# Attention 0 of a hybrid block spread over four earlier tiles, one pair of heads a tile, its results kept in memory; SiLU in tile 7

**Trace summary.** One profiled execution on the slowest core, in us unless ns is written; L12 is line 12 of the kernel. 1 busy time (PEld: TensorE's weight loads), 2 busy tenths in 40 slices (PEclk: granted clock), 3 DMA queues, 4 the chain that ended last, 5 costly groups with the idle time before them and its releaser, 6 DMA issues.

```text
span 2934.2 us, 46921 instructions; the slowest of 8 cores (2914.9 to 2934.2 us)
## 1 busy us (share of the span) xinstructions
PE 2773.7 (95%) x12760; PEld 1265.7 (43%) x12760; DVE 1477.4 (50%) x2413; ACT 1782.2 (61%) x2950; POOL 337.4 (11%) x489
## 2 busy tenths in 40 slices
PE   7899999999999997988989999999999999999997
PEld 3344444444444443433434444444444444444443
DVE  4345656565556657567557625425325325414442
ACT  2235767576666756458568575674784885886321
POOL 1101213030302031042032000000000000000000
PEclk9999999999999999999999999999999999999998
DMA  9996667576666765765755745446346246325674
GB/s 172 206 275 177 193 177 201 156 227 176 205 194 177 203 178 158 211 191 162 230 150 158 226 118 179 148 126 205 102 128 206 83 116 185 104 78 145 196 213 143
DMA packets 181287, 504.52 MB, mean 172 GB/s; under 512 B 24268, under 2 KB 24460, under 8 KB 179448
## 3 DMA queue, kind: packets, MB, share of 16 engines
q1 hardware_dynamic: 153840, 399.62, 44.8%
q0 software_dynamic: 26624, 100.85, 15.3%
q10 hardware_dynamic: 576, 1.05, 0.1%
HBM read 450.33 MB, written 112.72 MB: 192 GB/s over the span
## 4 chain that ended last, share of the span: by engine, by line
PE 73%; DMA 7%; DVE 6%; ACT 6%; issue 6%; POOL 1%; ACTq 0%; DVEq 0%; SPq 0%; POOLq 0%
PE ps L1239 27%; PE ps L1254 18%; PE ps L1210 8%; PE ps L1219 7%; PE ps L1264 6%; PE ps L1337 4%; DMA AR<-gu 2%; DMA AR<-dn 2%; PE ps L1180 1%; PE ps L1312 1%; DMA AR<-h 1%; ACT AR L1540 1%; DVE AR L1702 1%; ACT AR L1421 1%; ACT L1540 1%
## 5 line engine op out<-in xcount | busy, mean ns | idle before, releaser
L1239 PE MATMUL ps<-AR 128*128 128x512 bf16 x5632 | 1365.3, 381 | 47.9 <-DVE AR L1903 16.5
L1239 PEld LDWEIGHTS ps<-AR 128*128 128x128 bf16 x5632 | 547.6, 98 | 696.1 <-issue 88.6
L1421 ACT ACTIVATE AR<-ps 128x512 bf16<-128x512 f32 (+3 forms) x1152 | 623.4, 565 | 182.1 <-PE ps L1210 147.0
L1254 PE MATMUL ps<-AR 128*128 128x512 bf16 x2816 | 710.4, 383 | 12.2 <-DMA AR<-dn1b 5.7
L1210 PE MATMUL ps<-AR 96*128 96x512 bf16 (+4 forms) x1152 | 421.9, 366 | 48.5 <-ACT AR L1421 29.9
L1219 PE MATMUL ps<-AR 128*96 128x512 bf16 (+6 forms) x1152 | 419.9, 364 | 2.3 <-DVE AR L1865 2.0
L1254 PEld LDWEIGHTS ps<-AR 128*128 128x128 bf16 x2816 | 275.4, 98 | 333.2 <-issue 29.6
L1903 DVE SCALAR_TENSOR_TENSOR AR<-AR,ps 128x512 f32<-128x512 f32 x198 | 135.9, 686 | 388.9 <-ACT AR L1542 388.0
L1376 ACT ACTIVATE AR<-ps 128x512 f32<-128x512 f32 x192 | 113.8, 593 | 227.1 <-PE ps L1254 117.4
L1542 ACT ACTIVATE AR<-ps 128x512 f32<-128x512 f32 x198 | 117.9, 596 | 195.1 <-PE ps L1239 186.9
L1899 DVE TENSOR_TENSOR AR<-AR,ps 128x512 bf16<-128x512 f32 x154 | 105.4, 686 | 258.2 <-ACT AR L1540 147.4
(11 more groups left out here) (150 smaller groups left out, 2248.1 us busy)
## 6 DMA issues: line engine op xcount, KB each, us to landing
AR<-gu2b SPq DMA_DIRECT2D x176, 512.0 KB, 4.1
AR<-gu1b SPq DMA_DIRECT2D x132, 512.0 KB, 4.5
AR<-dn2b SPq DMA_DIRECT2D x128, 352.0 KB, 3.1
AR<-dn1b SPq DMA_DIRECT2D x112, 352.0 KB, 3.9
h<-AR SPq DMA_DIRECT2D x128, 256.0 KB, 4.6
AR<-h SPq DMA_DIRECT2D x128, 256.0 KB, 4.5
AR<-xT SPq DMA_DIRECT2D x116, 256.0 KB, 5.9
AR<-woutb SPq DMA_DIRECT2D x32, 512.0 KB, 4.1
```

Of the source, the lines that this page charges most:

```text
L1239: ins = e.matmul(ps, lhsT=Wv[:, o:o + 128], rhs=XN[kc], start=kc == 0, stop=kc == 7)
L1254: ins = e.matmul(ps, lhsT=Wv[:, o:o + 128], rhs=HID[j], start=j == 0, stop=j == 21)
L1421: e.activation(out=pt(a, t)[:, qlo:T], in_=ps[:, qlo:T], func=AF.Exp, scale=SCALE).then_inc(s_p, 1)
```

**Timings so far.**

| | us |
|---|---|
| median of 3 runs | 2940.94 |
| lowest, highest | 2940.13, 2945.54 |
| profiled execution | 2935.76 |
| its span, slowest core (0) | 2934.2 |
| spans of the 8 cores | 2914.9 to 2934.2 |
| PE busy | 2773.7 (95%) |
| ScalarE (ACT) busy | 1782.2 (61%) |
| VectorE (DVE) busy | 1477.4 (50%) |
| share of PE in the chain that ended last | 73% |

**Reference program.**

```python
def rms_norm(x, g): return x * lax.rsqrt(mean(x * x) + EPS) * g
def swiglu(x, w_gate, w_up, w_down):
    return (jax.nn.silu(x @ w_gate) * (x @ w_up)) @ w_down

def hybrid_mixer(h, ...):            # h: (8, 4096, 1024)
    proj = h @ w_in                  # lru_x | lru_gate | q_latent | kv_latent | rotary key
    y_lru = rg_lru(conv(x_lru)) * gelu(gate)                 # width 512
    y_mla = mla(q_lat, kv_lat, k_rope_raw, positions, ...)   # 8 heads, 96 wide keys, 64 wide values
    return concatenate([y_lru, y_mla]) @ w_out

mask = key_chunk <= q_chunk          # chunks of 64; softmax over the keys that are left

f = swiglu(rms_norm(h, g1), ...)     # D_FF 2816
h = h + 0.5 * rms_norm(f, g1_post)
m = hybrid_mixer(rms_norm(h, gm), ...)
h = h + rms_norm(m, gm_post)
f = swiglu(rms_norm(h, g2), ...)
h = h + 0.5 * rms_norm(f, g2_post)
```

**Patch.** Attention 0 leaves tile 7. Its four pairs of heads run in slots 24 to 28 (down units) of tiles 3, 4, 5 and 6, 11 steps each (8 steps and the lag). Before each, GpSimd loads one pair's keys, queries and values in slot 12; in slot 3 of the next tile it stores the pair's results to `YMd`, and all four are loaded again in tile 7 ahead of the output projection, which stays in slot 12. Attention 0 takes the narrow form of normalising (32 rows, two multiplications a head) in place of the 64-row one. TG becomes 8: tile 7 gates with SiLU and one VectorE pass. Attention 1 runs in slots 1 to 11 of tile 8 in place of 3 to 11, and its first loads are issued in slot 25 of tile 7. The latent weights are loaded again once and not twice. Two of tile 7's weight conversions on GpSimd move to other slots.

```diff
--- before.py
+++ after.py
@@ -44,7 +44,7 @@
 WRITE_BACK = (0, 8, 9, 11, 12, 13, 15, 5, 6, 7, 18, 19, 20, 21, 10, 1, 4, 14, 16, 17, 2, 3)
 INPUT_STEP = 7
 STORE_STEP = 16
-CONVERT = [(n, s) for n in range(2, NT) for s in (2, 9, 20, 25, 28)] + [(NT, s) for s in (6, 10, 17, 20)]
+CONVERT = [(n, s) for n in range(2, NT - 1) for s in (2, 9, 20, 25, 28)] + [(NT - 1, s) for s in (2, 6, 14, 17, 20)] + [(NT, s) for s in (6, 10, 17, 20)]
 DOWN_SLOT = (0, 1, 2, 3, 4, 5, 6, 0, 1, 2, 3, 4, 0, 1, 2, 3)
 MIXER_WEIGHTS = {1: ("lat", 0), 8: ("lru", 0), 14: ("q", 0), 18: ("lru", 1), 20: ("kv", 0), 22: ("lru", 2), 25: ("lru", 3)}
 WEIGHT_ORDER = [MIXER_WEIGHTS[s] for s in sorted(MIXER_WEIGHTS)]
@@ -139,11 +139,32 @@
     return 12 if n in LATE else 8
 
 
+EARLY = (3, 4, 5, 6)
+EARLY_SLOTS = (24, 25, 26, 27, 28)
+PAIR = 8 + LAG
+
+
+def score_step(a, t):
+
+    if a == 0:
+        return 8 * (t // PAIR) + t % PAIR if t % PAIR < 8 else None
+    return t if t < 32 * (a + 1) else None
+
+
+def value_step(a, t):
+
+    if a == 0:
+        return 8 * (t // PAIR) + t % PAIR - LAG if t % PAIR >= LAG else None
+    return t - LAG if t >= LAG else None
+
+
 def attention_slots(a):
 
     n = a + 7
-    if a < 2:
-        return [(n, s) for s in range(3, 12)]
+    if a == 0:
+        return [(n, s) for n in EARLY for s in EARLY_SLOTS]
+    if a == 1:
+        return [(n, s) for s in range(1, 12)]
     if a == 2:
         return [(n - 1, s) for s in (28, 29)] + [(n, s) for s in range(8)]
     return [(n - 1, s) for s in range(22 if a == 3 else 18, 30)] + [(n, s) for s in range(8)]
@@ -154,6 +175,11 @@
     out = {}
     for a in range(NT):
         slots = attention_slots(a)
+        if a == 0:
+            m = len(EARLY_SLOTS)
+            for k, slot in enumerate(slots):
+                out[slot] = (0, PAIR * (k // m) + PAIR * (k % m) // m, PAIR * (k // m) + PAIR * (k % m + 1) // m)
+            continue
         weight = [10 if a == 2 and s >= 22 else 22 if s >= 22 else 16 for _, s in slots]
         total = 32 * (a + 1) + LAG
         done = 0
@@ -165,7 +191,7 @@
 
 
 ATT = attention_steps()
-TG = NT - 1
+TG = NT
 
 
 def key_units(a):
...
@@ -223,17 +249,17 @@
 def unit_loads():
 
     out = {}
-    for a in range(3):
+    for a in (1, 2):
         for u in key_units(a):
             old = unit_there(a, *u)
             if old is None:
-                slot = (a + 7, 0) if a < 2 else (NT, 24)
+                slot = (NT, 24) if a == 2 else (NT, 0) if unit_place(a, *u) == 3 else (NT - 1, 25)
             else:
                 slot = release_slot(a, unit_left(a, *old) - pairs_before(a) - 1 + LAG)
             out.setdefault(slot, []).append(("keys", a, u))
         for j in range(4):
             if j < 2:
-                slot = (a + 7, 0) if a < 2 else (NT, 24)
+                slot = (NT - 1, 25) if a == 1 else (NT, 24)
             else:
                 slot = release_slot(a, 4 * (a + 1) * (2 * j - 2) - 1)
             out.setdefault(slot, []).append(("queries", a, j))
@@ -294,10 +320,11 @@
 
     def put_attention(a, t):
         nkc = 4 * (a + 1)
-        if t < 8 * nkc:
-            put((3, 4, 5), ("s", a, t))
-        if t >= LAG and (t - LAG) % nkc == 0:
-            h = (t - LAG) // nkc
+        ts, tv = score_step(a, t), value_step(a, t)
+        if ts is not None:
+            put((3, 4, 5), ("s", a, ts))
+        if tv is not None and tv % nkc == 0:
+            h = tv // nkc
             put((6 + h % 2,), ("pv", a, h))
 
     for n in range(NF):
...
@@ -503,6 +531,12 @@
         PT01 = [b16(o, T) for o in (54016, 30720, 31232, 31744)]
         PT2 = [b16(o, T) for o in (53760, 54272, 62208, 103936)]
 
+        KEYS0 = b16(81408, 1024).rearrange("p (h t) -> p h t", h=2)
+        QUERIES0 = b16(82432, 1024).rearrange("p (h t) -> p h t", h=2)
+        VALUES0 = b16(30720, 640).rearrange("p (s x) -> p s x", s=4)
+        HEADS0 = b16(82432, T)
+        PT0 = [b16(o, T) for o in (103936, 31360 - 128, 31744 - 256, 32000 - 384)]
+
         def unit_keys(a, p):
 
             return b16((UNITS if a < 2 else UNITS2)[p], 1024).rearrange("p (h t) -> p h t", h=2)
@@ -519,18 +553,22 @@
 
         def query(a, h, rows, qlo):
 
+            if a == 0:
+                return QUERIES0[0:rows, h % 2, qlo:T]
             return PAIR_Q[h // 2 % 2][0:rows, h % 2, qlo:T] if a < 3 else QT[0:rows, h, qlo:T]
 
         def key(a, h, kc, rows):
 
             at = slice((kc % 4) * 128, (kc % 4) * 128 + 128)
+            if a == 0:
+                return KEYS0[0:rows, h % 2, at]
             if streamed(a, kc):
                 return unit_keys(a, unit_place(a, h // 2, kc // 4))[0:rows, h % 2, at]
             return KT[kc // 4][0:rows, h, at]
 
         def pt(a, k):
 
-            return PT01[k % 4] if a < 2 else PT2[k % 4] if a == 2 else b16(ATT1 + 4096 + T * (k % 4), T)
+            return PT0[k % 4] if a == 0 else PT01[k % 4] if a == 1 else PT2[k % 4] if a == 2 else b16(ATT1 + 4096 + T * (k % 4), T)
 
         def rec(a, h):
 
...
@@ -1017,11 +1057,43 @@
                     else:
                         e.dma_start(out=unit_values(a, p), in_=Vd[t, :, :, 160 * j:160 * j + 160].rearrange("s p x -> p s x")).then_inc(d_un[p], 16)
 
+                def load_early(j):
+
+                    if j == 0:
+                        e.wait_ge(s_u, 44)
+                        e.wait_ge(*written_back(14))
+                        e.wait_ge(s_dn, 16)
+                        e.wait_ge(*down_written(11))
+                        for b in range(4):
+                            e.wait_ge(d_qts[b], 32)
+                        for b in (0, 1):
+                            e.wait_ge(d_kts[b], 32)
+                            e.wait_ge(d_vs[b], values_stored(1, 0))
+                        e.wait_ge(d_krs, 16)
+                    else:
+                        e.wait_ge(s_pv, 8 * j)
+                        e.wait_ge(d_bd, 16 * (j + 1))
+                    e.dma_start(out=KEYS0[96:100, :, :], in_=later[:, 0:1024].rearrange("p (h t) -> p h t", h=2)).then_inc(d_un[0], 16)
+                    e.dma_start(out=QUERIES0[96:100, :, :], in_=barred[:, 0:1024].rearrange("p (h t) -> p h t", h=2)).then_inc(d_un[0], 16)
+                    e.dma_start(out=KEYS0[0:64, :, :], in_=KTd[0, 2 * j:2 * j + 2, :, :].rearrange("h p t -> p h t")).then_inc(d_un[0], 16)
+                    e.dma_start(out=KEYS0[64:96, :, :], in_=KRd[0, :, :].unsqueeze(1).broadcast_to([32, 2, T])).then_inc(d_un[0], 16)
+                    e.dma_start(out=QUERIES0[0:96, :, :], in_=QTd[0, 2 * j:2 * j + 2, :, :].rearrange("h p t -> p h t")).then_inc(d_un[0], 16)
+                    e.dma_start(out=VALUES0, in_=Vd[0, :, :, 160 * j:160 * j + 160].rearrange("s p x -> p s x")).then_inc(d_un[0], 16)
+
+                def store_early(j):
+
+                    e.wait_ge(s_y, 2 * j + 2)
+                    e.dma_start(out=YMd[j, :, :], in_=HEADS0).then_inc(d_bd, 16)
+
+                def load_barred():
+
+                    e.wait_ge(s_s, pairs_before(1))
+                    e.wait_ge(d_bd, 16 * 5)
+                    for p in (0, 1):
+                        e.dma_start(out=PAIR_Q[p][96:100, :, :], in_=barred[:, 0:1024].rearrange("p (h t) -> p h t", h=2)).then_inc(d_bar, 16)
+
                 def load_pair(a, j):
 
-                    if a == 0 and j == 0:
-                        for p in (0, 1):
-                            e.dma_start(out=PAIR_Q[p][96:100, :, :], in_=barred[:, 0:1024].rearrange("p (h t) -> p h t", h=2)).then_inc(d_bar, 16)
                     if j == 0:
                         for b in range(4):
                             e.wait_ge(d_qts[b], 16 * 2 * (a + 1))
@@ -1052,6 +1124,12 @@
                         e.wait_ge(d_yls[b], 16 * 2 * (a + 1))
                     if a < 3:
                         e.wait_ge(s_qp, 8 * (a + 6))
+                    if a == 0:
+                        e.wait_ge(s_kp, 4 * 6)
+                        e.wait_ge(s_vp, 4 * 6)
+                        e.wait_ge(d_bd, 16 * 5)
+                        for c in range(4):
+                            e.dma_start(out=ym(0, c), in_=YMd[c, :, :]).then_inc(d_yl, 16)
                     if a == 1:
                         e.wait_ge(s_pv, unit_left(1, 1, 1))
                     for c in range(4):
@@ -1060,13 +1138,13 @@
                 def reload_lat(a):
 
                     e.wait_ge(s_pv, pairs_before(a + 1))
+                    e.wait_ge(d_pw, 16 * 10)
+                    e.dma_start(out=WLAT, in_=wlatc[:, :]).then_inc(d_pw, 16)
+
+                def reload_projections(a):
+
+                    e.wait_ge(s_wo, 8 * a + 8)
                     e.wait_ge(d_pw, 16 * (9 + 2 * a))
-                    e.dma_start(out=WLAT, in_=wlatc[:, :]).then_inc(d_pw, 16)
-
-                def reload_projections(a):
-
-                    e.wait_ge(s_wo, 8 * a + 8)
-                    e.wait_ge(d_pw, 16 * (10 + 2 * a))
                     e.dma_start(out=WQKV, in_=wqkvc[:, :]).then_inc(d_pw, 16)
 
```

(63 more changed lines are left out.)

**After the run.** Change in run time: -0.20%.

Over 20 runs the changed kernel took 2935.43 us (median), the kernel before 2943.35 us. The ratio is 0.9980 with an interval of 0.9973 to 0.9987: 0.2% faster, some 6 us of 2940, where 14 us were forecast.

What follows compares the result with a forecast made beforehand. Tiles without attention were taken as bound by the matmuls, tile 7 as ended last by VectorE. The terms -38 + 15 + 12 - 3 gave -14 us, so 2926 us, with a range of 2908 to 2944.

Steps and rivals of the forecast that it cites:

- the sign: Whole kernel: faster by over 0.2% at 0.78, within 0.2% at 0.13, slower by over 0.2% at 0.09.
- Tile 7 will fall from 218 to about 180 us, 38 less: Tile 7: without attention 0, like tile 6 (161 us) plus output projection (15.3 us) and some wait for down weights.
- VectorE is what ends last in tile 7, and SiLU's saved pass is part of the cure: Tile 7: VectorE busy 145 us against 97 in tile 6, 15.1 us of it the gating pass of L1903.
- The 64 attention matmuls cost 15 us among dense ones: Tiles 3 to 6: the moved matmuls cost three quarters of 20.4 us busy time, some 15 us.
- 2 to 4 us of new waits a tile, 12 us in all: Tiles 3 to 6: allowance for new TensorE waits from moved attention, 2 to 4 us each, 12 us in all.
- three suspects that the prediction named: Tiles 3 to 6, each: 8 exponentials on ScalarE, two heads to normalise, three banks for side units instead of five.
- the exponentials' table loads: Tiles 3 to 6: reloads around every exponential, with late normalising, stall each some 10 us in the slower case, 2955 us.
- the fewer banks: Tiles 3 to 6: side units have three banks in place of five; no separate size given.
- late normalising: Tiles 3 to 6: with table reloads, stalls each some 10 us in the slower case, 2955 us; slower by over 0.2%: 0.09.
- Tile 8 gains 3 us by spreading its attention: Tile 8: attention spread over eleven slots in place of nine, about 3 us less.
- The sum, -14 us: Whole kernel: -38 (tile 7) + 15 (matmuls) + 12 (new waits) - 3 (tile 8) = -14 us.

**Why the prediction had the sign right and the gain more than twice too large.**

The main cause of the measured outcome: taking attention 0 out of tile 7 saved 33 us there (the tile went from 211.4 to 182.7 us, with 4.5 us of a new stall in it), and 26 us came back. 10 us of them are the moved matmuls, and 16 us are a stall of TensorE in the first slot of tiles 4 to 7, behind each tile that now holds a pair of heads, because VectorE normalises the two heads (3.4 us each) ahead of the rotary products that must be read before TensorE's next projections can take over their banks. With the normalising cut to plain copies the stall fell from about 4 to 1 us a tile and the kernel took 2913.3 us; with made-up normalisings of about the same length in the same two slots of the old kernel, and nothing else, the stall was there and larger (6 us a tile, 0.74% slower).

- **Tile 7 will fall from 218 to about 180 us, 38 less.** The level after was nearly right: 182.7 us, of which 4.5 are the inherited stall in its first slot, so 178 us of its own (2.1 to 6.0 of them a wait for gate weights that the tile did not have before). The level before was read on one core, the slowest: over six cores the tile had 211.4 us, from 205.7 to 217.2. The gain of the tile itself is 33 us, not 38. This step, the size of the saving, failed by 5 us.
- **VectorE is what ends last in tile 7, and SiLU's saved pass is part of the cure.** Half right. With tanh kept in tile 7 and attention gone, the tile took 182.9 us, so taking attention away was enough: TensorE's wait for the gating fell from about 10 us (9.9 to 11.2 over six cores) to about 4 (3.5 to 4.3). The SiLU half of the change is worth nothing measurable. It removed those last 4 us, but TensorE then waited 2.1 to 6.0 us for gate weights in place of 0 to 2.5; and ScalarE loaded tables 28 times in tile 7 where the kernel with tanh loaded them 19 times.
- **The 64 attention matmuls cost 15 us among dense ones.** They cost 9.6 us, 2.4 us in each of tiles 3 to 6: even the three quarters of their busy time were too much. In a dense stream the recorded times of single matmuls overlap: one of 128x512 is recorded with 0.38 us, and 16 in a row take 3.62 us, 0.23 us each.
- **2 to 4 us of new waits a tile, 12 us in all.** The stall was 3.6 to 4.5 us a tile, 16 us, at and above the top of what was allowed: this step failed by 4 us. Its place was not seen either: not in the slots that attention uses, where TensorE waited for nothing, but in the first slot of the next tile. Of the three suspects that the prediction named, the exponentials' table loads and the fewer banks are cleared, and late normalising is the one. With the normalising cut to copies and all the rest kept, 0.7 to 0.8 us of the stall were left. After the change ScalarE loads tables in slots 24 to 29 five times a tile instead of four, and the projections that stall take over the banks of the same two heads' query projections as before. One more load is 1283 ns by the trace. The Trainium skill, "ScalarE: Activation LUTs", section "What ACT_TABLE_LOAD costs", states the same ~1283 ns for the load, and the trace agrees; the drain of ~1380 ns that the section adds to it for a switch does not show as idle time of ScalarE (one load in slot 28 of tile 5 starts at 931.59 us, 0.02 us behind the end of the activation ahead of it, and the next activation follows 0.01 us behind the load).
- **Tile 8 gains 3 us by spreading its attention.** It gained 1.2 us, which is less than the spread between cores (standard deviation 2.5 us and more), out of two effects that were both missed. Issuing attention 1's first loads a few slots earlier, in tile 7, gave 4.7 us (226.0 to 221.3 us with attention 1 in slots 3 to 11); spreading it over slots 1 to 11 took 4.3 us back (221.3 to 225.6), as a load that waits for attention then stood ahead of a store of new keys in GpSimd's order, and ScalarE waited 3.7 us for that store. With attention 1 left in slots 3 to 11 and all else changed, the kernel took 2924.7 us, a ratio of 0.9941.
- **The sum, -14 us.** With the measured terms it is -33 + 10 + 16 - 1 = -8 us, and the ratio says -6 us (-4 to -8). The saving of tile 7 was sized too large by 5 us, the stall too small by 4 and tile 8 too large by 2, and only the matmuls, sized 5 us too large, went the other way: that the error is 6 us and not 11 is luck. Tile 9 grew by 1.4 us (its first slot went from 14.8 to 16.5 us), which no run explains; with it the terms give -7 us.

What stays open: whether the normalising can be put where VectorE is idle. Attention two slots earlier did not do it (tiles 3 to 6 took 2 us more each), since VectorE then idled 8.9 us for the first head and did the rest nearly in one piece. Another way was not tested: the late rotary product itself waits 2.18 us for a sum on GpSimd, which stands behind a store that waits for VectorE, and this wait was there before the change too; with the sum ahead of the store that product could start 2.2 us earlier, an estimate from the trace. Nor was the wait of 2.1 to 6.0 us for gate weights in tile 7.

**What to carry to other kernels.**

When work is moved into a stage that is bound by the matmuls, cost every engine that it brings along at the place in that engine's own order where it will stand, and follow what stands behind it there: the free slots of TensorE were real, but VectorE, at 60% busy over the tile, had no slack in exactly these slots, and the bill came a slot or two later, in a projection that has nothing to do with the moved work. Read the base of a sum over all cores, not on the slowest. Read the order of a queue that issues transfers like that of an engine: twice here a store or a sum that others waited for stood on GpSimd behind an entry that waited itself. And test the parts of a bundled change one by one: here one part was worth nothing (SiLU in tile 7, where the wait that it removed uncovered one for weights), one gained 5 us unnoticed (earlier loads), and one lost 4 us (the spread of attention 1).

**What the runs showed of the hardware.**

A wait of TensorE can cost more than its own length. After the 3.10 us wait in the first slot of tile 6 the 16 matmuls took 5.30 us, where 16 with no wait ahead took 3.62, and the granted clock of that stretch was 0.68, a mix of its two levels, 1.2 and 2.4 GHz:

```profile
core 5: us, PE busy (x) PEld busy (x) DVE busy (x) ACT busy (x) POOL busy (x), PEclk, DMA share, GB/s
950.50:955.80 5.30, 5.14 (x17) 1.94 (x18) 2.98 (x5) 0.00 (x0) 4.08 (x5) 0.68 0.21 69
```

After a wait of 4.33 us, in the old kernel with the made-up normalisings in slots 27 and 28, they took 6.21 us. With waits of only 0.98 and 0.53 us (the normalising cut short) the matmuls behind took 1.89 us for 8 and the granted clock of the whole slot was 1.00. So of the 4 us that a tile lost, about 2.3 are the wait (3.10 us in place of 0.59 and 0.22) and 1.7 the clock (5.30 in place of 3.62 us).

It does not happen each time. In tiles 4 to 6 of the six cores, 14 of the 18 such waits (3.05 to 3.26 us) were followed by a stretch at the lower clock and 4 were not; with the made-up normalisings all 18 were (4.33 to 4.47 us); with the normalising cut short no wait of up to 1.74 us in these tiles was, and the only longer one, 2.01 us, was.

The Trainium skill, "TensorE: Matmul & The Clock Gate", section "HAM oscillation — how this bites in real kernels", describes this pattern, a wait ahead of a group of matmuls after which the group starts at the slow clock. The trace agrees that the clock falls with the wait, but not always at the group's start: in the row above, the first four matmuls were still recorded with 376 to 378 ns each, and those from the sixth to the twelfth with 634 ns.
